# Row gathers of two expert tables issued one and one in place of eight and eight

### What does this kernel compute?

```python
def one_chunk(xc):                                   # 128 tokens
    q = (xc @ w_query).reshape(C, PEER_HEADS, 2, PEER_KEY_DIM)
    s = jnp.einsum('chpd,hpnd->chpn', q, subkeys)
    s1, i1 = lax.top_k(s[:, :, 0], PEER_TOPK)
    s2, i2 = lax.top_k(s[:, :, 1], PEER_TOPK)
    ...                                              # top 16 of the 256 sums, their expert numbers idx
    gate = jax.nn.softmax(top_s, axis=-1)
    act = jax.nn.gelu(jnp.einsum('chkd,cd->chk', u_tbl[idx], xc), approximate=False)
    coef = gate * act
    return jnp.einsum('chk,chkd->cd', coef, v_tbl[idx])
```

### What does the change do?

GpSimd's program alone is changed. After the eight `u` gathers of group 0, it issues for every group K a `v` gather of K and a `u` gather of K + 1 in turn, eight times; the last group's `v` gathers stand alone. Each gather keeps its own wait. The wait for the next step's experts moves in front of the first `v` gather of the group before them.

```diff
--- before.py
+++ after.py
@@ -644,41 +644,43 @@
                     row[j], None, table,
                     bass.IndirectOffsetOnAxis(ap=expert[n % 2][:, k:k + 1], axis=0)).then_inc(landed[j], 16)
 
-            def first_group():
+            def first_rows():
 
                 pool.wait_ge(expert_ready, 1)
                 for j in range(GROUP):
                     if j % 2 == 0:
                         early_weights_used(j)
                     gather(u_row, j, u_table, 0, j, u_landed)
-                for j in (6, 7, 0, 1, 2, 3, 4, 5):
+
+            def u_of(K, j):
+
+                pool.wait_ge(dot_done, GROUP * (K - 1) + j + 1)
+                gather(u_row, j, u_table, K // GROUPS, (K % GROUPS) * GROUP + j, u_landed)
+
+            def v_of(K, j):
+
+                if K == 0:
                     if j == 6:
                         pool.wait_ge(first_near, 1)
                         pool.sem_inc(slot_clear, 1)
                     if j % 2 == 0:
                         early_weights_used(U_SLOTS + j)
-                    gather(v_row, j, v_table, 0, j, v_landed)
-
-            def gather_group(n, g):
-
-                K = GROUPS * n + g
-                if K == 1:
+                elif j < BY_PE:
+                    pool.wait_ge(v_used, BY_PE * (K - 1) + j + 1)
+                else:
+                    pool.wait_ge(v_added, K)
+                gather(v_row, j, v_table, K // GROUPS, (K % GROUPS) * GROUP + j, v_landed)
+
+            first_rows()
+            for K in range(GROUPS * STEPS):
+                if K == 0:
                     pool.wait_ge(expert_ready, 2)
-                elif g == 0:
-                    pool.wait_ge(expert_ready, n + 2)
-                for j in range(GROUP):
-                    pool.wait_ge(dot_done, GROUP * (K - 1) + j + 1)
-                    gather(u_row, j, u_table, n, g * GROUP + j, u_landed)
-                for j in range(GROUP):
-                    if j < BY_PE:
-                        pool.wait_ge(v_used, BY_PE * (K - 1) + j + 1)
-                    else:
-                        pool.wait_ge(v_added, K)
-                    gather(v_row, j, v_table, n, g * GROUP + j, v_landed)
-
-            first_group()
-            for K in range(1, GROUPS * STEPS):
-                gather_group(K // GROUPS, K % GROUPS)
+                elif (K + 1) % GROUPS == 0 and K + 1 < GROUPS * STEPS:
+                    pool.wait_ge(expert_ready, (K + 1) // GROUPS + 2)
+                for i, j in enumerate((6, 7, 0, 1, 2, 3, 4, 5) if K == 0 else range(GROUP)):
+                    v_of(K, j)
+                    if K + 1 < GROUPS * STEPS:
+                        u_of(K + 1, i)
 
 
         @block.tensor
```

### What did one profiled run look like?

How to read it: one execution, slowest core, us unless ns; L and a number is a source line. 1 busy time by engine, 2 the same in 40 slices (tenths; PEclk the granted TensorE clock), 3 DMA queues, 4 the chain that set the end, 5 groups by cost and what they waited for, 6 DMA issues and landing times.

```text
span 1554.5 us, 15358 instructions
## 1 busy us (share of the span) xinstructions
PE 1281.6 (82%) x4877; PEld 741.3 (48%) x4877; DVE 1058.6 (68%) x2495; ACT 362.7 (23%) x841; POOL 981.9 (63%) x1038
## 2 busy tenths in 40 slices
PE   9999978797679978758877898879988896667776
PEld 8996634453335545323444455545444462222332
DVE  3377667766778566737666857567687777777775
ACT  1111322121222313222221231333221222111111
POOL 0066577666676746656567664566756777777773
PEclk9999989998789999878988899999998998788888
DMA  9689999999999999999999999999999999999996
GB/s 331 205 323 370 397 403 409 404 404 408 409 409 404 394 402 407 404 402 407 405 396 405 408 399 400 404 387 409 403 406 409 409 395 409 405 399 409 410 409 268
DMA packets 197678, 607.63 MB, mean 391 GB/s; under 512 B 17564, under 2 KB 50404, under 8 KB 197604
## 3 DMA queue, kind: packets, MB, share of 16 engines
q0 software_dynamic: 147456, 536.94, 87.4%
q1 hardware_dynamic: 50016, 69.73, 12.7%
q10 hardware_dynamic: 132, 0.04, 0.0%
HBM read 605.59 MB, written 1.05 MB: 390 GB/s over the span
## 4 chain that ended last, share of the span: by engine, by line
DMA 32%; PE 30%; DVE 18%; POOL 9%; issue 9%; ACT 1%; DVEq 0%; ACTq 0%; POOLq 0%
DMA rows<-in_peer_u,expert 31%; PE sums L851 18%; DVE rows L1663 11%; POOL rows L643 9%; PE banks L727 7%; DVE h L1654 3%; PE banks L744 1%; PE sums L736 1%; PE banks L736 1%; DMA rows<-in_peer_v,expert 1%; PE sums L863 1%; ACT soft_diag L1223 1%; PE banks L806 0%; DMA vec_rows<-in_conv_kernel 0%; DVE coef L1682 0%
## 5 line engine op out<-in xcount | busy, mean ns | idle before, releaser
L851 PE MATMUL sums<-rows,soft_diag 128*128 128x512 f32 x1764 | 859.6, 649 | 245.7 <-ACT soft_diag L1223 245.5
L1663 DVE SCALAR_TENSOR_TENSOR rows<-rows,xn_near 128x1024 f32<-128x1024 f32 x512 | 607.8, 1218 | 298.4 <-DMA rows<-in_peer_u,expert 292.9
L851 PEld LDWEIGHTS sums<-rows,soft_diag 128*128 128x128 f32 x1764 | 362.9, 209 | 710.9 <-issue 497.2
L643 POOL DMA_INDIRECT rows<-in_peer_v,expert x512 | 496.1, 969 | 316.0 <-PE sums L851 136.9
L643 POOL DMA_INDIRECT rows<-in_peer_u,expert x512 | 483.7, 945 | 236.6 <-issue 137.0
L1215 ACT ACTIVATE gelu<-dots 128x8 f32<-128x8 f32 (+1 forms) x65 | 13.5, 208 | 694.5 <-DVE rows L1663 693.3
L1223 ACT ACTIVATE soft_diag<-ident,coef 128x128 f32<-128x128 f32 x446 | 137.4, 388 | 28.9 <-DVE coef L1682 28.9
L1654 DVE SCALAR_TENSOR_TENSOR h<-rows,coef,h 128x1024 f32<-128x1024 f32 x63 | 80.7, 1281 | 0.0
L727 PE MATMUL banks<-xT,wring 128*128 128x128 f32 x576 | 69.3, 281 | 4.9 <-DMA wring<-in_attn_w_q 4.4
L727 PEld LDWEIGHTS banks<-xT,wring 128*128 128x128 f32 x576 | 68.2, 197 | 9.4 <-issue 8.9
L1215 ACT ACT_TABLE_LOAD x41 | 52.6, 1283 | 1.4 <-DVE rows L1663 0.7
(11 more groups left out here) (200 smaller groups left out, 962.2 us busy)
## 6 DMA issues: line engine op xcount, KB each, us to landing
wring<-in_w_kv SPq DMA_DIRECT2D x14, 1024.0 KB, 16.7
rows<-in_peer_u,expert POOLq DMA_INDIRECT x512, 12.7
rows<-in_peer_v,expert POOLq DMA_INDIRECT x512, 12.6
wkept<-in_peer_w_query SPq DMA_DIRECT2D x8, 1024.0 KB, 17.0
rows<-in_conv_w_in SPq DMA_DIRECT2D x7, 1024.0 KB, 12.0
wring<-in_peer_w_query SPq DMA_DIRECT2D x7, 1024.0 KB, 12.2
wring<-in_attn_w_q SPq DMA_DIRECT2D x7, 1024.0 KB, 16.5
wkept<-in_conv_w_out SPq DMA_DIRECT2D x4, 1024.0 KB, 12.0
```

The lines of the kernel that those rows point to most:

```text
L643: nc.gpsimd.indirect_dma_start(row[j], None, table, bass.IndirectOffsetOnAxis(ap=expert[n % 2][:, k:k + 1], axis=0)).then_inc(landed[j], 16)
L851: last = nc.tensor.matmul(sums[:, half, :], diag[:, k % GROUP, :], v_row[k % V_SLOTS][:, half * 512:(half + 1) * 512], start=(first and k ...
L1663: nc.vector.scalar_tensor_tensor(out=u_row[j], in0=u_row[j], scalar=1.0, in1=xn_near[:, :, :].rearrange("p a d -> p (a d)"), op0=ALU.mult, ...
```

### How long did it take before?

| what | value |
|---|---|
| median of 3 runs | 1556.49 us (1555.89 to 1556.7) |
| profiled execution | 1556.39 us, span of its records 1554.5 us |
| DMA queue of the gathers | 536.94 MB, 87.4% of the 16 engines' span |
| DMA queue of weights, input and output | 69.73 MB, 12.7% |
| TensorE matmul busy | 1281.6 us (82%), mean granted clock 0.905 of full speed |
| VectorE busy | 1058.6 us (68%) |
| GpSimd busy | 981.9 us (63%), 1024 gathers in it |

### What did the forecast say?

Transfers were taken to bound the kernel where the change acts; 0 us for the loop, 2.7 us at the start, 2.7 us at the following head and nothing at the end gave 1556.5 + 5.4, about 1562 us, range 1553 to 1580.

### Faster or slower?

New time over old: 1.0155, so slower.

The changed kernel takes 1580.58 us (median; 1576.62 to 1584.82), against 1556.59 us before: ratio 1.0155, 95% interval 1.0139 to 1.0171, 24.0 us more. Its profiled execution took 1577.33 us, with a span of 1575.4 us.

A forecast was written before the change was run, and what follows sets the result against it.

The forecast's parts named there:

- The transfers bound the kernel, so nothing can be won: From 1300 to 1540 us: DMA busy throughout at 406 GB/s, 1.29 us a gather against GpSimd's 1.23, so little to win.
- The loop has enough slack: 0 us: Plain loop: the waiting first-table gather comes 24.5 us after the row, the chain takes about 17; 7.5 us left for 4.7.
- At the start the first second-table gather now waits for the experts: Start: experts written at 122.9 us put the ninth gather at 132.8 in place of 130.16, 2.7 us later.
- the same again one head later: The following head: the same wait for experts, behind convolution work on VectorE, an estimate of 2.7 us again.
- its two halves: The two waits for experts, at the start and at the following head, 2.7 us each.
- The mixer's groups cost nothing: Groups of layer 1 with mixer work between them: no term in the sum, named only as what could make the loss grow.
- tail case: Layer 1: the loss grows if the mixer's VectorE work between the groups eats the loop's 2.8 us of slack repeatedly.
- The sum: Whole kernel: 1556.5 + 5.4, about 1562 us.
- the end: After the last row: nothing moves, as the last eight gathers are those of before.
- the slack of 2.8 us: Plain loop: the slack set by 7.5 us left over against a latency of 4.7 us with an empty queue.

### Why the prediction had the direction right and the size wrong

The change made the kernel 24.0 us slower (1580.58 against 1556.59 us), where 5.4 us and a range of 1553 to 1580 us were forecast. The cause of most of it: in the new order the last second-table rows (of `v`) of a group land only with the last first-table rows (of `u`) of the next group. TensorE's sum of the group, VectorE's addition of its eighth row, and the products that follow the sum in TensorE's program then end late, and with them the search for the next experts. GpSimd, which now waits for these experts before the group's eight second-table gathers and no longer behind them, has fewer gathers under way, and the DMA runs short. With eight and eight put back in the 32 groups that carry the mixer, and the alternation left everywhere else, the kernel took 1561.19 us, 20.0 us less of a loss; with it put back in the first 16 groups alone, 16.3 us of loss stayed. So 16 to 20 of the 24.0 us are lost among the mixer's groups.

- *The transfers bound the kernel, so nothing can be won.* Right. In the loop at the end the alternating order moved 408 GB/s against 406. Taking rows of the two tables in turn cost the transfers nothing there.
- *The loop has enough slack: 0 us.* Right, and for the reason given. From the added row to the new experts VectorE took 15.5 us before and after, and the loop at the end held its rate.
- *At the start the first second-table gather now waits for the experts: 2.7 us, and the same again one head later, 5.4 us.* Right as a mechanism. The first of these gathers waited 9.57 us for experts written at 122.96 us, and the 33rd gather went out 3.4 us later than before; the next such wait took 8.74 us. With eight and eight in the first 16 groups the kernel took 1573.51 us, so the start is worth 7.7 us, give or take 4; with the alternation in the start and the plain loops alone it was 4.0 us above the kernel before. The forecast lies between, but no run measured its two halves singly.
- *The mixer's groups cost nothing, but for a tail case in which VectorE's work eats the slack.* This is the step that failed. The sum priced the loop, the start and the end, and had no term for the 32 groups with the mixer, where the runs put 16 to 20 us; the slack of 2.8 us had been worked out in a loop that has no such work. Among the mixer's groups VectorE waited up to 11.06 us at once for a gelu that stands behind TensorE's products.
- *What was left out.* Only VectorE's chain was followed. The late second-table row also ends TensorE's sum later, and the work that stands behind it in the programs of TensorE and ScalarE. In group 38 VectorE waited 11.06 us for the gelu in place of 4.68, and GpSimd stood still for 15.38 us, until 0.27 us after the next experts were written; from 1004 to 1035 us the DMA moved 338 GB/s. With eight and eight in groups 36 to 39 alone that stretch moved 406 GB/s and the kernel took 1570.1 us: 10.5 us hang on one pile-up. The Trainium skill says on its page "DMA: Bandwidth & Descriptors", section "Anatomy of one DMA — SWDGE (gpsimd) path", that DMA engines do not wait on semaphores and that any such wait is spent in the issuing sequencer before dispatch. The trace agrees: the DMA share fell to 0.86 in that stretch, while GpSimd stood at one gather and issued none of those behind it.

The parts were also taken singly. The eight-and-eight order, with its second-table gathers merely held as long as the new order holds them, took 1563.38 us: letting up to seven fewer gathers go out before one must wait for VectorE costs 6.8 us with no alternation at all. There the early wait for experts made no such stall (3.73 us ahead of group 39), so the stall needs the late rows as well. With the addition of the eighth row moved behind the eight dots, the changed kernel took 1570.51 us: the row that holds VectorE's dots in their middle is worth 10.7 us. These two and the 10.5 us of the one pile-up add to 28.0 us, more than 24.0, so they overlap; how the spread part of the mixer's loss divides between the first two was not settled. Landing the second table's rows earlier within the alternation is no cure: with its gathers four rows ahead the kernel took 1609.19 us, where GpSimd waited 240.8 us for the sums that free their buffers, against 40.1 us in the changed kernel and 136.9 us in the kernel before. Not tested: the wait for experts behind the second-table gather that stands ahead of the first one in need of them, one place later than in the change.

### What carries over to other kernels?

Where one in-order queue feeds two streams with few buffers, count for each stream how many issues may go out between an issue and the first one that waits for its consequences; an order that evens out the arrivals can shorten that count for both. A wait that moves forward in such a queue also holds the issues behind it that do not need it. Price such a count in the stage with the most other work, not in the cleanest loop, and follow the delay into every engine that works in program order behind the late data, not only into the one that waits first.

### What did the runs show of the hardware?

The median time from issue to landing of a gather fell from 12.7 and 12.6 us (first and second table) to 9.2 and 9.1 us over the whole execution, and from 10.8 and 11.2 to 6.6 us from 1300 to 1540 us. That loop still moved 408 GB/s against 406, so the shorter queue cost it nothing. Where GpSimd stood still longest, the rate fell to 338 GB/s over 31 us.
